# An eight-core transformer trunk: the first value projection fed by the un-normalised stream

### Which function is being tuned?

```python
for i in range(4):
    hn = rmsnorm(h, norm_g[i])                      # h * rsqrt(mean(h*h) + eps) * g
    if i < 2:
        u, v, gate = split(hn @ w_in[i], 3)         # 3 x 2048 channels
        v = layernorm(gelu(v), ln_g, ln_b)          # over the 2048 channels of a token
        sv = spatial mix of v over blocks of 128 tokens + bias
        mix = (gelu(u) * sv * silu(gate)) @ w_out[i]
    else:
        if first time: k, v = split(rmsnorm(h, kv_norm_g) @ w_kv, 2)   # shared by both layers
        mix = (stick_breaking(q, k, v) * silu(gate)) @ b_w_out
    h = h + mix
    h = h + sigmoid(h @ ple_gate_w[i]) * (p[i] @ ple_w[i])
return rmsnorm(h, final_g)
```

### What was edited?

1. **Phase 0's first projection** multiplies the weights with the stream times the norm's gain alone (`XR4`, written by VectorE as each piece of the stream lands), not with the normalised stream. The norm's factor of a token, which is one number per partition of the product, is applied as the `scale` operand of the GELU (`R0`). Norms 0 and 1 get scratch of their own (`FIRST`, in a tile unused in this phase). Their sums are VectorE's (`DVE_SUMS`), their partition sums and broadcasts stand in TensorE's list after items 1, 6, 9 and 13 (`FIRST_SUMS`), the normalised blocks, which u and gate still need, after VectorE's statistics 12 to 27 (`first_norms`).
2. **The stream** is laid out by groups, in memory and in `H`; the first two groups come in four transfers of 512 KB each, each with its own semaphore, the other two groups later, behind waits on items 11 and 23 in SyncE's queue, in two transfers of 1 MB each. The output is laid out in the same way.
3. **GpSimd's queue at the start**: two weight units first, the next two after norm 0's power and after half of the second group has landed, then, after norm 1's power, the constants and `wst`.
4. **`spatial_bias`** is split; its mask and scalings (`spatial_parts`) stand after statistics 24 of phases 0 and 2.
5. **Key/value phases**: sums of norms 10, 11 and 12 move from GpSimd to VectorE, the chain's links stand earlier in the lists, the value items run with the channel block outside, so that two slots of the ring come free after the eighth of 16 items, and two of the refills move.

```diff
+DVE_SUMS = (0, 1, 10, 11, 12, 23)
+FIRST_SUMS = {1: ("ms", 0), 6: ("ms", 1), 9: ("bc", 0), 13: ("bc", 1)}
...
     elif p == 4:
-        put(10, 0, 1, 10, 10, 11, 12, 13, 14, 2)
-        put(11, 18, 1, 27, 27, 28, 28, 30, 31, 8)
+        put(10, 0, 1, 9, 9, 10, 11, 12, 13, 4)
+        put(11, 13, 1, 22, 22, 23, 24, 25, 26, 2)
     else:
-        put(12, 0, 1, 10, 10, 11, 12, 13, 18, 2)
+        put(12, 0, 1, 9, 9, 10, 11, 12, 18, 2)
...
+    R0 = sb("R0", [128, 8], F32)
...
+    XR4 = XK[:, 0:8192].rearrange("p (s k t) -> p s k t", s=2, t=512)
+    FIRST = [XK[:, 8192 + n * 4096:12288 + n * 4096].bitcast(F32) for n in range(2)]
...
-        pe.wait_ge(*at("cst"))
         pe.wait_ge(*at("cstf"))
-        for n in (0, 1):
-            norm_bit(("ms", n))
-            norm_bit(("bc", n))
...
-                    if c == 0 and ii % 4 == 0:
+                    if p > 0 and c == 0 and ii % 4 == 0:
                         pe.wait_ge(*at("hn_made", 2 * p + ii // 4, 7))
                     for k in range(8):
-                        i_ = pe.matmul(PS[b][:, :], lhsT=ht[:, ii // 4, k, (ii % 4) * 128:(ii % 4 + 1) * 128],
+                        if p == 0 and c == 0 and ii % 4 == 0:
+                            pe.wait_ge(*at("raw_made", ii // 4, k))
+                        i_ = pe.matmul(PS[b][:, :], lhsT=(ht if p else XR4)[:, ii // 4, k, (ii % 4) * 128:(ii % 4 + 1) * 128],
...
+                    if p == 0 and c * 8 + ii in FIRST_SUMS:
+                        norm_bit(FIRST_SUMS[c * 8 + ii])
             if half(p) == 0:
+                pe.wait_ge(*at("cst"))
                 pe.wait_ge(*at("wst_masked", layer(p)))
...
+                if p == 0 and n < 2:
+                    pe.wait_ge(*at("hn_made", n, 7))
...
-            for st in range(2):
-                for vc in range(2):
+            for vc in range(2):
+                for st in range(2):
                     wv = [weights(("WVV", "a", p, vc * 2 + kh)).rearrange("p (k c) -> p k c", k=4) for kh in range(2)]
...
-        for n in (0, 1):
-            for k in range(8):
-                square(n, k)
-            root(n, bank["bc", n])
+        for k in range(8):
+            square(0, k)
+        for k in range(4):
+            square(1, k)
...
                     act.wait_ge(*at("v_acc", p, c, ii))
+                    if p == 0 and c == 0 and ii % 4 == 0:
+                        act.wait_ge(*at("rst_made", ii // 4))
                     act.activation(out=GV3[:, ii, c * 512:(c + 1) * 512], in_=PS[bank["v", p, c, ii]][:, :],
-                                   func=AF.Gelu).then_inc(*done("v_gelu", p, c, ii))
+                                   func=AF.Gelu, scale=R0[:, ii:ii + 1] if p == 0 else 1.0).then_inc(*done("v_gelu", p, c, ii))
+                    if p == 0 and c * 8 + ii < 4:
+                        square(1, 4 + ii)
+                    if p == 0 and c * 8 + ii in (11, 15):
+                        root((c * 8 + ii - 11) // 4, bank["bc", (c * 8 + ii - 11) // 4])
...
+        def raw(n, k):
+            dve.wait_ge(*at(f"x{n}_{k // 2}"))
+            dve.tensor_scalar(out=XR4[:, n, k, :], in0=H4[:, n, k, :], scalar1=gain_of(n)[:, k:k + 1], scalar2=None, op0=ALU.mult) \
+                .then_inc(*done("raw_made", n, k))
+
+        def first_norms(t):
+            if t in (3, 7):
+                diagonal(t // 4)
+            elif 12 <= t < 28:
+                normalise((t - 12) // 8, (t - 12) % 8)
+
         for n in (0, 1):
+            for k in range(8):
+                raw(n, k)
+                if k > 0:
+                    add_square(n, k)
             mean(n, bank["ms", n])
-            diagonal(n)
-            for k in range(8):
-                normalise(n, k)
...
+                    if p == 0:
+                        first_norms(c * 8 + ii)
+                    if p % 2 == 0 and (c, ii) == (3, 0):
+                        spatial_parts(l)
...
-        pool.dma_start(out=CST[:, :], in_=cst_d[:, :]).then_inc(*done("cst", by=16))
         pool.memset(MHALF[:, :], -0.5).then_inc(*done("mhalf"))
-        for _ in range(NS):
+        for _ in range(2):
             load_next("WV")
-        spatial_weights(0)
         pool.wait_ge(*at("mhalf"))
         for n in (0, 1):
-            for k in range(1, 8):
-                add_square(n, k)
             inverse_root(n)
+            if n == 0:
+                pool.wait_ge(*at("x1_1"))
+                for _ in range(NS - 2):
+                    load_next("WV")
+        pool.dma_start(out=CST[:, :], in_=cst_d[:, :]).then_inc(*done("cst", by=16))
+        spatial_weights(0)
...
-                if n in (27, 28, 31, 32):
+                if n in (24, 25, 32, 33):
                     load_next("WVV")
...
-        for st in range(4):
-            for k in range(8):
-                sp.dma_start(out=H3[:, k, st * 512:(st + 1) * 512], in_=x_d[k * 128:(k + 1) * 128, st * 512:(st + 1) * 512]) \
-                    .then_inc(*done(f"x{st}", by=16))
-            if st == 0:
-                spatial_bias_in(0)
+        def stream_in(g, c, n):
+            c0 = g * 4096 + c * 512
+            return sp.dma_start(out=H[:, c0:c0 + n * 512], in_=x_d[:, c0:c0 + n * 512])
+
+        for g in range(2):
+            for i in range(4):
+                stream_in(g, 2 * i, 2).then_inc(*done(f"x{g}_{i}", by=16))
+        sp.wait_ge(*at("v_acc", 0, 1, 3))
+        for i in range(2):
+            stream_in(2, 4 * i, 4).then_inc(*done("x2", by=16))
+        spatial_bias_in(0)
+        sp.wait_ge(*at("v_acc", 0, 2, 7))
+        for i in range(2):
+            stream_in(3, 4 * i, 4).then_inc(*done("x3", by=16))
         spatial_bias_in(1)
```

More of the change, by code:

```diff
@@ L645, in mean_square @@
             for i in range(4):
-                i_ = pe.matmul(PS[b][:, i:i + 1], lhsT=SQ[:, i * 128:(i + 1) * 128], rhs=ONESF[:, 0:1], start=True,
+                i_ = pe.matmul(PS[b][:, i:i + 1], lhsT=sums_of(n)[0][:, i * 128:(i + 1) * 128], rhs=ONESF[:, 0:1], start=True,
                                stop=True)
@@ L653, in spread @@
             pe.wait_ge(*at("dg_made", n))
-            pe.matmul(PS[b][:, :], lhsT=ONESF, rhs=DG, start=True, stop=True).then_inc(*done("bc_acc", n))
+            pe.matmul(PS[b][:, :], lhsT=ONESF, rhs=spread_of(n)[0], start=True, stop=True).then_inc(*done("bc_acc", n))
         def norm_bit(x):
@@ L920, in square @@
                     act.wait_ge(*at("pin_acc", n // 2 - 2, 7, 1))
-            elif k == 1 and n > 0:
+            elif k == 1 and n > 1:
                 if n <= NB0 + 1:
@@ L929, in square @@
                 act.wait_ge(*ple_made(n - NB0 - 4 if n < NF0 else 4 + g, k))
-            act.activation(out=SQ if k == 0 else SQT, in_=H3[:, k, cols(n)], func=AF.Square) \
+            if n < 2:
+                act.wait_ge(*at(f"x{n}_{k // 2}"))
+            act.activation(out=sums_of(n)[min(k, 1)], in_=H4[:, norm_group(n), k, :], func=AF.Square) \
                 .then_inc(*done("sq_made", n, k))
@@ L934, in root @@
             act.wait_ge(*at("bc_acc", n))
-            act.copy(out=RSB, in_=PS[b][:, :]).then_inc(*done("rsb_made", n))
+            act.copy(out=spread_of(n)[1], in_=PS[b][:, :]).then_inc(*done("rsb_made", n))
         def norm_bit(x):
@@ L1023, in cast @@
             act.wait_ge(*at("bh_out", b, d))
-            act.copy(out=HTB[:, b % 2, d, :], in_=H3[:, d, group(b) * 512:(group(b) + 1) * 512]) \
+            act.copy(out=HTB[:, b % 2, d, :], in_=H4[:, group(b), d, :]) \
                 .then_inc(*done("bcast_made", b, d))
@@ L1061, in normalise, with add_square @@
                 .then_inc(*done("hn_made", n, k))
+        def add_square(n, k):
+            dve.wait_ge(*at("sq_made", n, k))
+            if k > 1:
+                dve.wait_ge(*added(n, k - 1))
+            a, t = sums_of(n)
+            dve.tensor_tensor(out=a, in0=a, in1=t, op=ALU.add).then_inc(*done("last_added", n, k))
         def norm_bit(x):
-            if x[0] == "eps":
+            if x[0] == "sq" and x[2] > 0 and x[1] in DVE_SUMS:
+                add_square(x[1], x[2])
+            elif x[0] == "eps":
                 mean(x[1], bank["ms", x[1]])
@@ L1218, in add_out @@
         def add_out(b, d):
-            hv = H3[:, d, group(b) * 512:(group(b) + 1) * 512]
+            hv = H4[:, group(b), d, :]
             dve.wait_ge(*at("bout_acc", b, d))
@@ L1237, in embed_add @@
         def embed_add(b, d):
-            hv = H3[:, d, group(b) * 512:(group(b) + 1) * 512]
+            hv = H4[:, group(b), d, :]
             dve.wait_ge(*at("bmul_made", b, d))
             dve.tensor_tensor(out=hv, in0=hv, in1=sig_of(b, d), op=ALU.add).then_inc(*done("last_ple", b, d))
-        def add_square(n, k):
-            dve.wait_ge(*at("sq_made", n, k))
-            if k > 1:
-                dve.wait_ge(*added(n, k - 1))
-            dve.tensor_tensor(out=SQ, in0=SQ, in1=SQT, op=ALU.add).then_inc(*done("last_added", n, k))
         def norm_mean(n):
@@ L1315, in add_square @@
                 pool.wait_ge(*added(n, k - 1))
```

(10 more changed lines are left out.)

51 lines of the change are left out of this document (30 added, 21 removed).

### Where does the old version spend its time?

One profiled execution on the slowest core, in us unless ns is written; L12 is line 12 of the kernel. 1 busy time (PEld: TensorE's weight loads), 2 busy tenths in 40 slices (PEclk: granted clock), 3 DMA queues, 4 the chain that ended last, 5 costly groups with the idle time before them and its releaser, 6 DMA issues.

```text
span 2329.5 us, 36295 instructions; the slowest of 8 cores (2320.1 to 2329.5 us)
## 1 busy us (share of the span) xinstructions
PE 2023.3 (87%) x9273; PEld 912.8 (39%) x9460; DVE 1581.7 (68%) x2187; ACT 852.9 (37%) x1583; POOL 1014.5 (44%) x1185
## 2 busy tenths in 40 slices
PE   0699999999999999999999766798988787889886
PEld 0244444444444444444444322333443332334332
DVE  0367644774557735586432699999876999999755
ACT  1233113330134302332033244454544555555432
POOL 2223110320114201231023387797865789798741
PEclk9999999999999999999999889898999998989998
DMA  8148645795657956598454456678765776788765
GB/s 200 19 83 126 109 64 81 101 127 85 92 73 107 120 71 79 77 121 115 64 82 65 101 117 127 143 147 153 165 156 138 149 162 138 161 166 187 160 177 146
DMA packets 362356, 276.99 MB, mean 119 GB/s; under 512 B 306480, under 2 KB 308784, under 8 KB 361520
## 3 DMA queue, kind: packets, MB, share of 16 engines
q0 software_dynamic: 30320, 111.88, 34.5%
q1 hardware_dynamic: 331840, 162.78, 31.5%
HBM read 304.67 MB, written 29.36 MB: 143 GB/s over the span
## 4 chain that ended last, share of the span: by engine, by line
PE 62%; DVE 13%; issue 9%; POOL 6%; ACT 4%; DMA 3%; SPq 1%; DVEq 1%; another core or an unknown queue 0%; POOLq 0%; ACTq 0%
PE ps L681 10%; PE ps L734 9%; PE ps L711 8%; PE ps L717 8%; PE ps L839 6%; PE ps L747 5%; DVE BP L1200 3%; PE ps L803 3%; POOL SQQ L1316 3%; PE ps L868 3%; PE ps L854 2%; DVE BP L1204 2%; POOL HTO L1398 2%; PE ps L821 2%; DVE BP L1197 2%
## 5 line engine op out<-in xcount | busy, mean ns | idle before, releaser
L1398 POOL TENSOR_TENSOR HTO<-BP 128x512 bf16<-128x512 f32 (+1 forms) x480 | 428.8, 909 | 182.4 <-DVE BP L1197 114.7
L995 ACT ACTIVATE ps<-ps 128x512 f32<-128x512 f32 (+3 forms) x640 | 318.7, 519 | 322.9 <-PE ps L803 306.7
L1289 POOL DMA_DIRECT2D RING<-wts x176 | 96.7, 551 | 776.6 <-PE ps L734 212.2
L1200 DVE TENSOR_TENSOR_SCAN BP<-ps,BP,CST 128x512 f32<-128x512 f32 x256 | 314.3, 1266 | 14.0 <-ACT ps L995 9.8
L803 PE MATMUL ps<-XK,MISC 128*128 128x512 bf16 (+3 forms) x625 | 207.7, 366 | 120.8 <-DVE BP L1200 63.7
L1316 POOL TENSOR_TENSOR SQQ<-SQQ 128x512 f32<-128x512 f32 x161 | 209.0, 1298 | 191.9 <-ACT SQQ L930 191.1
L839 PE MATMUL ps<-HTA,RING 128*128 128x512 bf16 x991 | 270.3, 407 | 17.5 <-DVE HTA L1060 8.9
L734 PE MATMUL ps<-XK,RING 128*128 128x512 bf16 x1002 | 226.2, 385 | 12.7 <-DVE XK L1138 11.6
L1197 DVE TENSOR_TENSOR_SCAN BP<-ps,CST 128x512 f32<-128x512 f32 (+3 forms) x256 | 196.5, 806 | 39.1 <-ACT ps L995 38.1
L821 PE MATMUL ps<-AT_ALL,GV 128*128 128x512 bf16 (+3 forms) x640 | 166.1, 376 | 24.8 <-DMA AT_ALL<-HTO 10.7
L930 ACT ACTIVATE SQQ<-H 128x512 f32<-128x512 f32 x192 | 120.0, 630 | 140.3 <-POOL SQQ L1316 121.2
(11 more groups left out here) (92 smaller groups left out, 3134.9 us busy)
## 6 DMA issues: line engine op xcount, KB each, us to landing
RING<-wts POOLq DMA_DIRECT2D x144, 512.0 KB, 6.8
RING<-wb SPq DMA_DIRECT2D x96, 512.0 KB, 4.2
wb<-wts POOLq DMA_DIRECT2D x40, 512.0 KB, 11.0
RING<-wb SPq DMA_DIRECT2D x64, 320.0 KB, 3.5
RING<-wts POOLq DMA_DIRECT2D x32, 320.0 KB, 5.2
H<-x SPq DMA_DIRECT2D x32, 256.0 KB, 12.2
y<-H SPq DMA_DIRECT2D x32, 256.0 KB, 5.0
AT_ALL<-HTO SPq DMA_TRANSPOSE x288, 3.2
```

What stands on the lines that cost most here:

```text
L995: act.activation(out=z, in_=z, func=AF.Sigmoid, scale=-float(SCALE)).then_inc(*done("sn_made", u))
L1200: dve.tensor_tensor_scan(out=P3[:, ii, 0:512][:, ::-1], data0=PS[u % Z_RING][:, :], data1=MASK, initial=P3[:, ii, 512:513], op0=ALU.mult, ...
L1398: pool.tensor_tensor(out=AA[u % (2 * AA_PAIRS)][:, c0:], in0=before, in1=left, op=ALU.subtract).then_inc(*done("a_made", u))
```

### What were the times without the change?

| what | us |
| --- | --- |
| median of 3 runs (2329.27 to 2334.2) | 2331.97 |
| the profiled execution's own time | 2330.59 |
| its span on the slowest core (cores: 2320.1 to 2329.5) | 2329.5 |
| TensorE busy in the span | 2023.3 (87%) |
| VectorE busy | 1581.7 (68%) |
| GpSimd busy | 1014.5 (44%) |
| ScalarE busy | 852.9 (37%) |
| share of TensorE in the chain that ended last | 62% |

### What was expected?

TensorE, busy 87% of the span, can gain only where it waits, mostly at the start. 54.7 - 1.0 + 3.5 + 7.6 = 64.8 us off the profiled 2330.59 gives 2265.8; 2266.5 was named, range 2257 to 2278.

### What happened to the run time?

New time over old: 0.970, so faster.

The changed kernel takes 2262.64 us (median) where the kernel before takes 2331.65 beside it: ratio 0.970, 95% interval 0.9687 to 0.9713, a gain of 69.0 us where 64.8 were predicted (2266.5, range 2257 to 2278). Its profiled execution took 2262.99 with a span of 2261.9; the cores lie between 2252.1 and 2261.9. Ratios use only executions in which neither die was granted a lower clock than the other (three of the changed kernel's four, 2261.99 to 2262.99), and of run 11's profile, which is not one of these, only the undisturbed die is read.

The account below looks back on a forecast made before the run.

Parts of the forecast that it names:

- The start: Stretch up to the loop over u and gate: loop to start at 89.9 us against 144.6, 54.7 us saved.
- the last piece carries two blocks: Start: two blocks remain at the first group's last landing, so item 0 ends 2.4 us after it.
- T: Start: landing of the first group's last piece, worked out as 19.6, taken as 20 us, bounds 15 to 24.
- Phases 0 and 2, the mask: Row product's 2.9 us waits go: 1.0 taken off in phase 0 for later waits, 3.5 us gained in phase 2.
- Key/value phases: The 4.51 us stall, the lower clock behind it and smaller waits go: 7.6 us saved, bounds 6 and 8.
- The rest at nothing: Other edits (layout of stream and output, GELU scale operand, scratch tiles) were costed at nothing; GELU scale adds 0.1 to 0.2.
- Weights late: Rival, chance 0.14: start's later weight pairs and loop's first units share engines with the stream; three pairs late give 2276.
- a wait on `RING` in phase 0: Sign against the prediction: it is wrong if TensorE waits for weights in phase 0.
- Key/value gain given back: Rival, chance 0.06: VectorE's fuller list or a held bank leaves 3 of the 7.6 us in key/value phases: 2271.
- Slow pitch: Rival, chance 0.05: transfer lines 64 KiB apart in memory, before 8, halve the stream's rate: 2277.
- TensorE staying at the lower level: Rival, chance 0.03: clock stays low through first projection and loop, 0.2 us more per matmul: 2420, slower.
- The first group not the gate: Rival, chance 0.04: at the start the second weight unit lands at 24 instead of 16, item 1 behind it: 2270.

Follow-up runs that it names:

- run 11: Changed kernel with the value items of the key/value phases back in the old order (token half outside, channel block inside); ratio 0.972 to the kernel before.
- run 7: Changed kernel with the first norm's mean behind both groups' products and sums, squares ahead of GELUs, second weight pair asked before the powers; ratio 0.9682 to the kernel before.
- run 6: Changed kernel with mask and scalings of the spatial table back behind the statistics of phases 0 and 2; ratio 0.9739 to the kernel before.
- run 1: Kernel before with the key/value part of the change alone; ratio 0.9964, 8.4 us.
- run 3: Changed kernel with the key/value part undone; ratio 0.9773 to the kernel before, 53 us.
- run 10: Changed kernel without SyncE's two waits ahead of the third and fourth group, all of the stream asked for at once; ratio 0.9711 to the kernel before.
- run 2: Kernel before with the new layout of stream and output alone, same 32 transfers; ratio 0.9995.
- run 8: On top of run 7, the first weight pair is asked for only when the stream's first piece has landed; ratio 0.968 to the kernel before.
- runs 5 to 10: The first of these is the changed kernel once more, no edit, ratio 0.9711 to the kernel before; the others are variants built on the changed kernel.
- run 9: On top of run 8, the stream's second group is held back until both first weight units have landed; ratio 0.9681 to the kernel before.

### Why was the prediction right, and where it missed?

**The start, 50.2 for 54.7.** Two misses add up. The first is the mark: I took 144.6 from the slowest core; over the eight cores it is 143.0 (1.6). The second is the step "the last piece carries two blocks". T was 19.2 (20 predicted) and the second weight unit was in at 16.0 (16 predicted). But the first piece landed at 11.23, the second at 16.2 and the last at 19.2, bunched, while a block needs 1.64, so at T four blocks had still to be squared, not two. (ScalarE's table load, 1.28 at 11.23, stands ahead of the first square, but the two squares behind it end 2.6 before the second piece lands.) Item 0 ended at 25.3 for 22.4, item 4 at 41.2 for 38.0, norm 1's partition sum at 47.0 for 44.0, and the loop on the core shown at 92.2 for 89.9, on average at 92.8: 2.9 late, and about 3 late from the first step on. The term that was mis-sized is this backlog: item 0 ended 6.1 behind T, not 2.4, of which two periods more are 3.3, and T gave 0.8 back; 1.6 + 2.9 is the 4.5.

The rest of the chain stood: the product takes 0.48 (0.43 taken), VectorE's idle time for the mean 4.50 (4.0), item 1 ran at the lower level, and run 7, which takes this wait out of the way of the products, lets item 4 follow without a gap. But the gap ahead of item 4's end was 3.4 in three pieces on the core shown, not one of about 7: the 21 matmuls from 30.26, which had to wait for the partition sum and ran in part at the lower level, filled the rest. GpSimd's power took 1.18 at 30.82, beside VectorE's products; 1.02 to 2.62 were the bounds. The 2.62 was for 128x8 numbers, a shape that takes 1.67 in phases 1 and 3; what VectorE's scalings added was 0.95.

No run takes the un-normalised projection apart from the sums on VectorE, so the share of each is argued from the traces alone. An estimate from the two periods: the 14 sums of the two norms at 1.64 for 2.19 would give 7.7 of the 50.2. Run 6 puts the mask at 2.7; most of the rest would be the projection that no longer stands behind the norms.

**Phases 0 and 2, the mask.** The 3.5 of phase 2 measured 3.9 (run 6), 4.8 less 0.9 that came back. The 1.0 that I took off phase 0 for a later wait did not show: with the mask back, the loop starts 2.7 later and the time grows by all of it.

**Key/value phases, 7.9 for 7.6**, shown by run 1 in isolation, by its absence in run 3, and in run 11 the share of the order, about 1.4.

**The rest at nothing.** Layout: 0.9995 alone. Waits ahead of the third and fourth group: no difference in run 10. The scale operand: a GELU takes 0.67 to 0.70 for 0.60, and TensorE does not wait for it.

**The rivals.** Weights late: not as priced, but not absent. On the core shown TensorE waits on `RING` once, for the first pair. On cores 5 and 6 it waits again, 0.8 and 1.6, for the loop's first unit; a wait on `RING` in phase 0 is one of the prediction's own signs of being wrong. On core 6:

```profile
94.72 1.89 PE L726 MATMUL ps<-HTA,RING 128*128 128x512 bf16 x8 [1.58 <-DMA RING<-wts]
```

That unit is asked for at 79.4, just behind the fourth group (2 MB, from 79.0), and lands at 94.4. Averaged over the cores it is 0.3 of the 2.9. In run 10, where all of the stream is in by then, it lands at 87.8 and no core waits for it, yet the loop starts at 92.9.

Key/value gain given back: out. Slow pitch: out (run 2). TensorE staying at the lower level: out; it rose during the items behind 30.26 (21 matmuls in 6.41, 0.31 each) and ran the last 144 in 31.24, 0.217 each. The first group not the gate: out, the second unit landed 3 us ahead of the last piece; run 8, which asks for the unit only once all eight pieces have been asked for, shows how such a start looks.

**The attention phases, 6.2 for nothing.** This term I did not foresee, and without it the time would have been near 2269, still in the range. It is more than one lucky profile: seven profiles of kernels that hold the new start and the key/value part (runs 5 to 10 and the first) lie between 1010.2 and 1012.6, the two of before at 1017.8 and 1021.9. The parts alone lie between: layout 1015.9, key/value part 1014.1, all but that part 1012.9. So neither the layout nor the key/value part gives all of it alone, as theories B and C of runs 1 and 2 would have it. A piece of it shows in the clock: in the second 10 us behind the first query matmul TensorE's granted clock (mean of the cores) is 0.71 and 0.72 before, 0.71 with the layout alone, 0.81 with all but the key/value part, 0.90 with the key/value part alone, 0.98 in both profiles of the changed kernel; in the first 10 us it is the other way round, 0.98 before and 0.85 changed. VectorE's 24th gate product of these phases starts at 403.4 and 402.0 before, 400.4 with the key/value part alone, and 398.5 and 397.2 changed, counted from that matmul. But the kernel of run 6 has 0.85 in the second 10 us and ends as early as any. Over all attention phases TensorE is busy 832.6 and 835.4 before, 829.1 and 828.5 changed, and idle 185.2 and 186.5 for 182.6 and 184.2. So more than half of the difference is matmuls that take less time; in the idle time the largest difference is the wait for weights near the end (1.7 and 4.1 for 0.4 and 0.8). Which part of the change brings this about, and what sets the level at that place, stays open; no run here was made for it.

### What carries over to other kernels?

A stream that lands in pieces feeds a chain only as fast as the chain's own period: count the blocks still undone when the last piece lands from the landing times of the earlier pieces, not from an even spread. Each engine works through its list in order: look in it for the instruction that waits for another engine's result with independent work queued behind it. Moving that one wait, with the squares and the weights that hang on it (run 7), was worth as much as the mask's move, and the two other orders of the transfers tried after it (runs 8 and 9) were worth nothing more. And a factor that is one number per partition of a product can be left to the activation behind it, so the matrix product need not wait for the norm.

### What did the hardware show beside?

- Two casting weight units of 512 KB took 13.5 us (median) when the next 2 MB of stream were in flight with them, and 8.7 with that stream held back (runs 8 and 9, core 1). Asked for ahead of all the stream they took 11.5 (the changed kernel), so holding the stream back changed more, 4.8, than the order of asking, 2.0.
- The TensorE level after a wait differs from core to core in one execution. In phase 0's output product of the changed kernel, behind a wait of 2.1 on every core, 32 matmuls took 10.01 on the slowest core, 0.31 each, and 7.30 on core 4; in run 9, 17 matmuls behind waits of 1.2 to 1.3 took 3.83 on core 1 and 6.47 on core 5.

```profile
222.33 10.01 PE L749 MATMUL ps<-XK,RING 128*128 128x512 bf16 x32 [2.14 <-DVE XK L1192]
```
